# First modulation of a two-block transformer kernel: sixteen loads get buffers of their own, TensorE takes half of the weighted sums

**Trace summary.** The page is one execution under the profiler, slowest core; times in us unless marked ns, Lnnn a source line. Parts: engine busy times, 40 slices in busy tenths (PEclk is TensorE's granted clock), DMA queues, the critical chain, the costliest instruction groups (busy, mean ns, idle before and its releaser), DMA issues.

```text
span 2954.2 us, 33128 instructions
## 1 busy us (share of the span) xinstructions
PE 2760.7 (93%) x13518; PEld 2294.5 (78%) x13518; DVE 1465.2 (50%) x2238; ACT 1081.9 (37%) x1661; POOL 216.9 (7%) x187
## 2 busy tenths in 40 slices
PE   4999899999997877999998999999999979999998
PEld 3887788887886766788887888877887767888887
DVE  7686577763236676555534333334425335433332
ACT  3675422222235555422324322232225333332222
POOL 1000100001003232100010000000001100100000
PEclk8999999999868988999999999999999979999999
DMA  7432255563300000232232223322223212223331
GB/s 259 136 115 100 72 188 175 185 198 96 96 22 15 29 15 9 78 100 92 90 105 63 97 96 98 98 75 95 98 72 107 65 36 93 79 93 100 98 95 57
DMA packets 78568, 280.01 MB, mean 95 GB/s; under 512 B 8576, under 2 KB 10944, under 8 KB 78160
## 3 DMA queue, kind: packets, MB, share of 16 engines
q1 hardware_dynamic: 78416, 277.88, 28.9%
HBM read 275.75 MB, written 2.10 MB: 94 GB/s over the span
## 4 chain that ended last, share of the span: by engine, by line
PE 86%; DVE 8%; ACT 5%; issue 1%; DMA 0%; DVEq 0%; ACTq 0%
PE bank L490 24%; PE bank L492 24%; PE bank L491 24%; PE bank L553 1%; PE bank L554 1%; PE bank L555 1%; PE bank L826 1%; PE bank L789 1%; ACT probs L1284 1%; DVE h_lo_f L1575 1%; DVE w_lo L1485 1%; DVE ada_acc L1508 1%; PE bank L827 1%; PE bank L868 1%; DVE probs L1978 1%
## 5 line engine op out<-in xcount | busy, mean ns | idle before, releaser
L490 PE MATMUL bank<-h_hi,w_hi 128*128 128x512 f32 (+1 forms) x2256 | 880.5, 390 | 36.2 <-DVE h_lo L1585 24.8
L491 PE MATMUL bank<-h_lo,w_hi 128*128 128x512 f32 (+1 forms) x2256 | 869.9, 386 | 0.0
L492 PE MATMUL bank<-h_hi,w_lo 128*128 128x512 f32 (+1 forms) x2256 | 869.6, 385 | 0.0
L1485 DVE TENSOR_TENSOR w_lo<-raw,w_hi 128x1024 fp32r<-128x1024 f32 (+2 forms) x430 | 526.4, 1238 | 485.3 <-ACT w_hi L979 485.1
L979 ACT ACTIVATE w_hi<-raw 128x1024 fp32r<-128x1024 f32 (+2 forms) x430 | 435.1, 1032 | 408.3 <-PE bank L492 353.6
L490 PEld LDWEIGHTS bank<-h_hi,w_hi 128*128 128x128 f32 x2256 | 430.1, 191 | 124.9 <-DVE h_lo L1585 28.3
L492 PEld LDWEIGHTS bank<-h_hi,w_lo 128*128 128x128 f32 x2256 | 429.9, 191 | 84.5
L491 PEld LDWEIGHTS bank<-h_lo,w_hi 128*128 128x128 f32 x2256 | 430.5, 191 | 82.3 <-issue 0.2
L492 PE MATMUL bank<-mid_hi,w_lo 128*128 128x512 f32 (+1 forms) x792 | 294.4, 372 | 0.0
L490 PE MATMUL bank<-mid_hi,w_hi 128*128 128x512 f32 (+1 forms) x792 | 293.3, 370 | 0.0
L491 PE MATMUL bank<-mid_lo,w_hi 128*128 128x512 f32 (+1 forms) x792 | 292.2, 369 | 0.0
(11 more groups left out here) (324 smaller groups left out, 3320.2 us busy)
## 6 DMA issues: line engine op xcount, KB each, us to landing
raw<-in_ada SPq DMA_DIRECT2D x96, 512.0 KB, 4.5
raw<-in_up SPq DMA_DIRECT2D x88, 512.0 KB, 3.6
raw<-in_bup SPq DMA_DIRECT2D x88, 512.0 KB, 3.5
raw<-in_down SPq DMA_DIRECT2D x32, 512.0 KB, 3.9
raw<-in_bdown SPq DMA_DIRECT2D x32, 512.0 KB, 3.6
raw<-in_b_conv SPq DMA_DIRECT2D x24, 512.0 KB, 3.4
raw<-in_down SPq DMA_DIRECT2D x16, 384.0 KB, 3.2
raw<-in_bdown SPq DMA_DIRECT2D x16, 384.0 KB, 3.1
```

Source lines behind the costliest of these rows:

```text
L490: e.matmul(out[:, tokens], hi[:, ws], src[0][:, k, tokens], start=first and i == 0, stop=False)
L491: e.matmul(out[:, tokens], hi[:, ws], src[1][:, k, tokens], start=False, stop=False)
L492: m = e.matmul(out[:, tokens], lo[:, ws], src[0][:, k, tokens], start=False, stop=last and i == nk - 1)
L1485: e.tensor_tensor(w_lo[q % SPLIT_SLOTS][:, 0:n], raw[slot][:, 0:n], hi.bitcast(F32), ALU.subtract).then_inc(weights_lo.up(q), 1)
```

**Starting point.**

| what | us |
| --- | --- |
| median of three runs (lowest, highest) | 2956.57 (2955.63, 2958.32) |
| the profiled execution's own time | 2955.93 |
| its span in the profile | 2954.2 |
| TensorE busy / VectorE busy / ScalarE busy / GpSimd busy | 2760.7 / 1465.2 / 1081.9 / 216.9 |
| first mean-of-squares matmul begins | 28.27 |
| last fold before the first projection begins, last bias added | 41.42, 43.29 |
| first matmul of the first projection begins | 46.13 |

**Reference program.**

```python
c_act = jax.nn.silu(c)                                   # 1 x 1024
for layer in range(DEPTH):                               # 2
    mod = c_act @ ada_w[layer] + ada_b[layer]            # 1024 x 6144 weight
    sh1, sc1, g1, sh2, sc2, g2 = [m[:, None, :] for m in jnp.split(mod, 6, axis=-1)]
    hmix = rmsnorm(x, norm_mix[layer]) * (1.0 + sc1) + sh1
    y = hgrn2_mixer(hmix, ...)                           # starts with hmix @ hg_w_in
    ...
def rmsnorm(x, g):
    xf = x.astype(jnp.float32)
    return xf * lax.rsqrt(jnp.mean(xf * xf, axis=-1, keepdims=True) + EPS) * g
```

**Change tried.** Sixteen tiles of 4 KB per partition (`staged`), in the region that the mixer's tiles use later, take the units of groups 0 to 3, so that none of their loads waits for a buffer; the ring of five serves the other units alone. `x` is loaded after four units instead of five. Of each of groups 0 to 3, TensorE takes quarters 1 and 3 from the raw weights: per unit, four output columns times two row slices, each an fp32 matmul of 128x128 weights and one column of `c_act`. VectorE keeps quarters 0 and 2. The two partial results of TensorE and the fold of VectorE's sum go to twelve columns of one bank; VectorE adds the three by a `tensor_reduce`, then the bias. ScalarE writes the eight squares to eight tiles, GpSimd adds none, and TensorE multiplies all eight by the constant (eight fp32 matmuls of 512 columns in place of two), after unit 8 of the stream in its program's order instead of after unit 12.

```diff
+STAGED = list(range(15)) + [16]
+def on_tensor(layer, group, quarter):
+    return layer == 0 and group < 4 and quarter % 2 == 1
...
+        staged = [at(f"staged{i}", 4 * KB * i, [P, UNIT]) for i in range(len(STAGED))]
+        def ring_at(u):
+            return u - sum(v < u for v in STAGED)
+        def raw_of(u):
+            return staged[STAGED.index(u)] if u in STAGED else raw[ring_at(u) % RAW_SLOTS]
...
             def fold(keep=0):                                  # TensorE
                 while len(walk.sums) > keep:
                     l, g, a = walk.sums.pop(0)
-                    out = open_bank(mod_ring[0], "mod", l, g)
-                    w.wait_ge(*ada_added(l, g, 3))
+                    begun = on_tensor(l, g, 1)
+                    out = bank("mod", l, g)[:, 8:12] if begun else open_bank(mod_ring[0], "mod", l, g)
+                    w.wait_ge(*ada_added(l, g, 2 if begun else 3))
                     w.wait_ge(*constants("ones"))
                     for i in range(4):
                         m = e.matmul(out[:, i:i + 1], ada_acc[a][:, i * P:(i + 1) * P], ones[:, 0:1], start=True, stop=True)
...
+                elif on_tensor(*index):
+                    part_of_mod(walk.u, *index)
                 elif index[2] == 0:
                     fold(keep=1)
-                elif index[2] == 3:
+                if kind == "a" and index[2] == 3:
                     walk.sums.append((index[0], index[1], index[1] % 2))
+                    if on_tensor(*index):
+                        fold()
...
+            def part_of_mod(u, l, g, kp):
+                out = open_bank(mod_ring[0], "mod", l, g) if kp == 1 else bank("mod", l, g)
+                w.wait_ge(*landed(u))
+                w.wait_ge(*start_act("c"))
+                for i in range(4):
+                    for j in range(2):
+                        m = e.matmul(out[:, 2 * (kp - 1) + i:2 * (kp - 1) + i + 1], staged[STAGED.index(u)][:, j * T + i * P:j * T + (i + 1) * P],
+                                     c_act[:, 2 * kp + j:2 * kp + j + 1], start=j == 0, stop=j == 1)
+                m.then_inc(filled.up("mod_part", l, g, kp), 1)
...
             while walk.u < 17:                                 # TensorE
                 step()
-                if walk.u == 12:
-                    mean_of_squares(0, 2)
+                if walk.u == 8:
+                    out = open_bank(S, "mean", 0, 2, 0)
+                    w.wait_ge(*constants("ones"))
+                    for k in range(KT):
+                        w.wait_ge(*norm_act("square", 0, k, 0, 2))
+                        m = e.matmul(out, mean_d[:, :], hh32[:, k, :], start=k == 0, stop=k == KT - 1)
+                    m.then_inc(filled.up("mean", 0, 2, 0), 1)
             fold()
...
             for k in range(KT):                                # ScalarE
-                if k >= 2:
-                    w.wait_ge(*norm_pool("sum", 0, 0, k - 2))
-                e.activation(square_slots[0][k % 2], x[:, k, :], ACT.Square).then_inc(norm_act.up("square", 0, k, 0, 2), 1)
+                e.activation(hh32[:, k, :], x[:, k, :], ACT.Square).then_inc(norm_act.up("square", 0, k, 0, 2), 1)
...
                     w.wait_ge(*filled("mod", l, g))            # VectorE, fold
                     w.wait_ge(cols_landed, 16)
+                    to, sums_at = mod[:, l, 4 * g:4 * g + 4], bank("mod", l, g)[:, 0:4]
+                    if on_tensor(l, g, 1):
+                        e.tensor_reduce(to, bank("mod", l, g)[:, 0:12].rearrange("p (s i) -> p i s", i=4), AX.X,
+                                        ALU.add).then_inc(mod_made.up("sum", l, g), 1)
+                        w.wait_ge(*mod_made("sum", l, g))
+                        sums_at = to
+                    e.tensor_tensor(to, sums_at, col("ada_b", 48 * l + 4 * g, 4), ALU.add).then_inc(mod_made.up(l, g), 1)
...
-                    for j in range(2):                         # VectorE, step
+                    quarters = () if on_tensor(l, g, kp) else (0, 1)
+                    for j in quarters:
...
-            square_sums_of(0)                                  # GpSimd
...
-            load_to(RAW_SLOTS)                                 # SyncE
+            load_to(4)
             e.dma_start(x[:, :, :], dram["x"]).then_inc(x_landed, 16)
```

More of the change, by code:

```diff
@@ L206, in build @@
         raw_landed = [sem(f"raw_landed{i}") for i in range(RAW_SLOTS)]
+        staged_landed = [sem(f"staged_landed{i}") for i in range(len(STAGED))]
         x_landed, cols_landed, cmp_landed, gup_landed = (sem(n) for n in ("x_landed", "cols_landed", "cmp_landed", "gup_landed"))
@@ L248, in build, with landed @@
         psum = [ctx.enter_context(nc.psum_tensor(f"bank{i}", [P, T], F32))[:, :] for i in range(8)]
+        staged = [at(f"staged{i}", 4 * KB * i, [P, UNIT]) for i in range(len(STAGED))]
[3 more added lines that the diff above has]
+            return staged[STAGED.index(u)] if u in STAGED else raw[ring_at(u) % RAW_SLOTS]
+        def landed(u):
+            if u in STAGED:
+                return staged_landed[STAGED.index(u)], 16
+            return raw_landed[ring_at(u) % RAW_SLOTS], 16 * (ring_at(u) // RAW_SLOTS + 1)
         def col(name, i=0, n=1):
@@ L974, in step @@
                 if kind == "w":
-                    q, slot = walk.n, walk.u % RAW_SLOTS
-                    w.wait_ge(raw_landed[slot], 16 * (walk.u // RAW_SLOTS + 1))
+                    q, source = walk.n, raw_of(walk.u)
+                    w.wait_ge(*landed(walk.u))
                     if q >= SPLIT_SLOTS:
                         w.wait_ge(*filled("unit", q - SPLIT_SLOTS))
-                    e.activation(w_hi[q % SPLIT_SLOTS][:, 0:n], raw[slot][:, 0:n], ACT.Copy).then_inc(weights_hi.up(q), 1)
+                    e.activation(w_hi[q % SPLIT_SLOTS][:, 0:n], source[:, 0:n], ACT.Copy).then_inc(weights_hi.up(q), 1)
                     walk.n += 1
@@ L1472, in fold @@
                     w.wait_ge(cols_landed, 16)
-                    e.tensor_tensor(mod[:, l, 4 * g:4 * g + 4], bank("mod", l, g)[:, 0:4], col("ada_b", 48 * l + 4 * g, 4),
-                                    ALU.add).then_inc(mod_made.up(l, g), 1)
+                    to, sums_at = mod[:, l, 4 * g:4 * g + 4], bank("mod", l, g)[:, 0:4]
[5 more added lines that the diff above has]
+                    e.tensor_tensor(to, sums_at, col("ada_b", 48 * l + 4 * g, 4), ALU.add).then_inc(mod_made.up(l, g), 1)
                     emptied["mod", l, g] = mod_made(l, g)
@@ L1478, in step @@
                 kind, name, index, n = plan[walk.u]
-                slot = walk.u % RAW_SLOTS
+                source = raw_of(walk.u)
                 if kind == "w":
                     q = walk.n
-                    w.wait_ge(raw_landed[slot], 16 * (walk.u // RAW_SLOTS + 1))
+                    w.wait_ge(*landed(walk.u))
                     w.wait_ge(*weights_hi(q))
                     hi = w_hi[q % SPLIT_SLOTS][:, 0:n]
-                    e.tensor_tensor(w_lo[q % SPLIT_SLOTS][:, 0:n], raw[slot][:, 0:n], hi.bitcast(F32),
+                    e.tensor_tensor(w_lo[q % SPLIT_SLOTS][:, 0:n], source[:, 0:n], hi.bitcast(F32),
                                     ALU.subtract).then_inc(weights_lo.up(q), 1)
@@ L1493, in step @@
                     acc = ada_acc[g % 2][:, :]
-                    w.wait_ge(raw_landed[slot], 16 * (walk.u // RAW_SLOTS + 1))
-                    for j in range(2):
+                    quarters = () if on_tensor(l, g, kp) else (0, 1)
+                    if quarters:
+                        w.wait_ge(*landed(walk.u))
+                    for j in quarters:
                         k = 2 * kp + j
-                        ws = raw[slot][:, j * T:(j + 1) * T]
+                        ws = source[:, j * T:(j + 1) * T]
                         if k == 0:
@@ L1506, in step @@
                             if kp > 0 and j == 0:
-                                w.wait_ge(*ada_added(l, g, kp - 1))
+                                w.wait_ge(*ada_added(l, g, kp - 2 if on_tensor(l, g, kp - 1) else kp - 1))
                             e.scalar_tensor_tensor(out=acc, in0=ws, scalar=c_act[:, k:k + 1], in1=acc, op0=ALU.mult,
@@ L2123, in square_sums_of @@
                         ssum, slot = square_sums[which], square_slots[which][k % 2]
-                        w.wait_ge(*norm_act("square", norm, k, which, 2 if norm == 0 else 0))
+                        w.wait_ge(*norm_act("square", norm, k, which, 0))
                         if k == 0:
@@ L2256, in load_to @@
                 for u in range(done[0], min(u1, len(plan))):
-                    s = u % RAW_SLOTS
-                    b = u - RAW_SLOTS
-                    if b >= 0:
+                    if u not in STAGED and ring_at(u) >= RAW_SLOTS:
+                        b = next(v for v in range(u) if v not in STAGED and ring_at(v) == ring_at(u) - RAW_SLOTS)
                         kind, name, index, n = plan[b]
```

(4 more changed lines are left out.)

**Predicted.** The prediction took TensorE to bound the first projection's start: last fold ending near 47 us, then a tail of 2.9 plus 0.2, so a start near 50, about 3.5 us later. It forecast 2959.5 us, range 2951 to 2964.

**Effect.** Change in run time: +0.19%.

| | before | changed |
| --- | --- | --- |
| median of 20 runs, us (lowest, highest) | 2956.36 (2954.27, 2959.79) | 2962.41 (2957.27, 2966.22) |
| the profiled execution's own time / span | 2955.93 / 2954.2 | 2962.42 / 2960.7 |
| TensorE busy / VectorE busy | 2760.7 / 1465.2 | 2795.6 / 1448.3 |
| first mean-of-squares matmul begins | 28.27 | 26.92 |
| last fold before the projection begins | 41.42 | 46.24 |

The ratio is 1.0019, with a 95% interval of 1.0012 to 1.0026: the kernel became about 6 us slower. The predicted 2959.5 was 2.9 us too low and on the right side: it put the change at about 3 us. The ratio lies inside the 0.2% on either side to which the prediction gave most of its chance (0.67), and its interval reaches past that.

A forecast was written before the change was run, and what follows sets the result against it.

The forecast's parts named there:

- the projection's start sets what the change is worth, and everything behind follows unchanged: First projection: TensorE works almost without gaps behind it; its start, 46.13 us before, moves to near 50, about 3.5 later.
- half clock at the projection's start costs as much as before: Start of the first projection: the half-clock stretch there was taken to cost the same in both kernels.
- narrow matmuls don't raise or hold the clock: TensorE's units ahead of the projection: 4.5 us at 0.1 us each behind the squares, the other 35 instructions at 0.22.
- The chance that the 128x128 ones would keep the clock up: Strongest opposing case: clock up from about 11 us, loads bound the end, last fold ends near 36, time 2950.
- the squares raise the clock and so pay for part of what follows: Eight wide squares after about 25 us: clock rises after some 5 us, and they end near 34.5.
- The narrow work at full clock behind them: Four units and two folds behind the squares, 80 instructions: 4.5 us of them at 0.1 us each.
- the end of four units and two folds: TensorE ahead of the squares: at half clock this work takes it from 7.3 to about 25 us.
- The last fold: TensorE's final fold ahead of the first projection: ends near 47 us, against 43.27 before.
- the tail: From the last fold's end to the first projection: 2.9 us before, growing by 0.2 for the reduction.
- the start before set by VectorE's sums and by loads that wait for buffers: First projection's start in the kernel before, 46.13 us: the change lets loads run ahead and halves VectorE's sums.

**Why the prediction was right in direction and short by half.**

**The main cause.** The change made TensorE the engine that ends last ahead of the first projection: VectorE's last sum ended at 32.0 us, TensorE's list at 48.1, and the projection could start only then. With the sums given back to VectorE, and the own buffers and the squares on TensorE kept, the projection started at 45.20 us in place of 51.17 and the kernel took 2955.61 us in place of 2962.41; with one quarter of each group on TensorE in place of two, 45.27 and 2955.55. The delay is the 128 narrow matmul instructions of the eight units. They took the place of sums for which VectorE needs about 1.55 us per unit when it works alone, while TensorE needs 3.5 us at half clock (1.2 GHz). The loads are not the cause: both of those runs have the same ones in the same order.

**Step: the projection's start sets what the change is worth, and everything behind follows unchanged.** The first half is right: the start moved by 5.0 us (46.13 to 51.17). The second is not, and the errors partly cancel. The prediction said that half clock at the projection's start costs as much as before. It lasted 5.7 us before (46.1 to 51.8) and 3.8 after (51.2 to 55.0), which gave a microsecond back: a later point of the mixer, its first mean of squares of a head, moved by only 4.0 us (140.2 to 144.2). Then the distance grew again, to 6.5 us at the end. More than half of this growth stands in one place, where the program is the same in both. The same matmul of a later projection starts 4.2 us apart (360.25 and 364.43), and the same step of VectorE a little later 5.6 us apart:

```profile
360.25 0.39 PE L490 MATMUL bank<-h_hi,w_hi 128*128 128x256 f32 x1 [2.40 <-DVE h_lo L1588]
364.43 0.39 PE L527 MATMUL bank<-h_hi,w_hi 128*128 128x256 f32 x1 [2.40 <-DVE h_lo L1635]
...
376.17 0.75 DVE L1640 SCALAR_TENSOR_TENSOR act<-bank,cols,act 128x511 f32<-128x511 f32 x1
381.79 0.75 DVE L1687 SCALAR_TENSOR_TENSOR act<-bank,cols,act 128x511 f32<-128x511 f32 x1
```

Between them TensorE's granted clock stayed full before the change (first row) and fell for some 3.4 us after it (the other two):

```profile
364.00:368.00 4.00, 4.00 (x19) 1.00 0.00 0
...
364.00:368.00 4.00, 3.57 (x20) 0.71 0.68 243
368.00:372.00 4.00, 4.00 (x20) 0.87 0.00 0
```

With the sums back on VectorE the clock fell there too (0.57 from 360 to 364 us), and the start's lead of 0.9 us over the kernel before had turned by the end into a lag of 0.9. With one quarter on TensorE it stayed at 1.00 there. So the half-clock stretches far behind the start differ between these profiles and are worth a microsecond or two either way. Each kernel has one profile, so it isn't shown whether the shifted start moved them or whether they differ from execution to execution.

**Step: narrow matmuls don't raise or hold the clock.** Right, and this carried the sign. I took it from a stretch with 64x64 weights, where the clock fell to 0.50 in spite of a TensorE that was always busy; it holds for 128x128 weights too. From 18.37 us TensorE was busy without a gap, and through two units and a fold, to 26.92, it still needed 0.22 us for each instruction. The chance that the 128x128 ones would keep the clock up, with a time of 2950, fell with the first two units: 32 instructions in 6.99 us. The Trainium skill ("TensorE: Matmul & The Clock Gate", section "What's actually happening") says that the gate is set by how busy TensorE has been, with 1.2 GHz as the idle and 2.4 GHz as the busy state. The two levels agree with this case; the rule doesn't if busy means having instructions under way, since TensorE had no gap from 18.37 to 48.08 us and its clock still stayed down through the first two units of that stretch and fell to 0.50 near 41.4 us, 5.4 us behind the last wide matmul.

**Step: the squares raise the clock and so pay for part of what follows.** Right. The eight squares were put at 9.5 us, with the rise after some 5 us; they took 9.1, and their instructions go from 0.85 to 0.43 us apart after 4.2. The narrow work at full clock behind them was put at 4.5 us and lasted 5.4, and the 32 instructions right behind them took 3.6 us. With the squares back on GpSimd the mean took 3.6 us, but those 32 instructions 7.0: from unit 5's landing to the projection 32.25 us against 32.80. TensorE's extra 5.5 us on squares were nearly free.

**The terms that were mis-sized.** Two small ones lie ahead of the projection. I let TensorE work without a pause to the end of four units and two folds near 25 us; it ended them at 26.9, since unit 1 landed at 8.31 and not near 7.3, and unit 5, which has the 2 MB of `x` ahead of it, at 18.37, with 1.36 us of idle time before it. The last fold was put at 47 and ended at 48.1; the tail of 3.1 us was right. So the start came 1.2 us later than my 50. The sum was also not carried through: a start near 50 is 3.9 us later than 46.13, the text said about 3.5, and the forecast lies 2.9 above the 2956.57 known then. The largest single term is the one put at nothing, what happens behind the projection's start: in the profiles 1.0 us was given back at once and 2.5 us were added by the end (1.4 of them near 364 us), 1.5 us in all. The late start (1.2 us), the sum cut short (0.9) and this make 3.6 us; the profiles are 6.5 us apart where the medians are 6.05, which takes off 0.45, and the median before was 0.2 us lower in the later runs, which leaves the miss of 2.9. That the errors behind the start partly cancel is luck.

**Where the expected gain went.** The prediction had the start before set by VectorE's sums and by loads that wait for buffers. It was the sums: from 17.47 us to the last fold the chain of the kernel before holds hardly a wait for a load. Part of their cost came from GpSimd. While GpSimd added the squares, six multiply-adds of VectorE took 8.21 us, and without it 4.82. The experiment that gave the squares back to GpSimd shows the same: two multiply-adds took 3.50 us in place of 1.54. So the change did free VectorE (13.2 us of busy time in the first 46 us against 32.5), and the loads did run ahead (DMA share 0.04 from 36 to 40 us against 0.98). None of this shows in the end, because the sum of group 3 can't be closed before TensorE is through its own list. Even without TensorE's share, buffers and squares bring the start only 0.9 us forward, to 45.20: the fold of group 0 stood behind the squares, and VectorE, idle for 4.3 us, went on only at 27.0 us.

**What to carry to other kernels.**

Before work is moved to an idle engine, put its price there beside the price where it was: here 3.5 us of TensorE per unit against 1.55 us of VectorE, and the idle engine becomes the bound when it takes half; one quarter of the units was about the balance. Matmuls of one column ran at TensorE's half clock here, and at full clock only for 3.0 to 5.4 us behind the eight wide ones. Look at what stands behind a long item in an in-order queue: eight wide matmuls ahead of a small fold made that fold start at 25.96 us in place of 12.36 and held VectorE idle for 4.3 us. And don't take a stage that the change leaves alone as fixed to the microsecond: its half-clock stretches differed between these profiles by a microsecond or two.

**What the runs showed of the hardware that was not expected.**

- A mix with two fifths of its time in 256-column matmuls (0.54 us wide, 0.79 us one column) did not hold the full clock: it fell after 3.7, 6.0 and 5.4 us of such work in one execution, the last two times without a gap in it.
- VectorE's multiply-adds of 128x512 slow down while GpSimd adds tiles of that size: two took 3.50 us in place of 1.54 when GpSimd's sum of squares was put back.
- The granted clock reads 1.00 until the first change that the record has. In the run with the squares back on GpSimd it reads 1.00 for 36 to 44 us, where 32 narrow instructions took 6.83 us, the pace of 1.2 GHz; in the changed kernel it reads 1.00 from 18.37 to 25.30 us at that same pace. The durations are the safer reading there:

```profile
36.00:40.00 4.00, 4.00 (x15) 1.00 0.01 4
40.00:44.00 4.00, 4.00 (x20) 1.00 0.09 9
```

- The landing of the same first loads differed by 1.2 us between the profiles of two kernels with the same order of loads, the changed one and the one with the squares back on GpSimd (unit 1 at 8.31 and 7.07, unit 5 at 18.37 and 17.10), and TensorE's chain moved with it. One profile of each doesn't show whether the kernel or the execution makes the difference.
